# A hybrid encoder step on one core: a pipelined input norm, decay sums made once, and RWKV outputs laid between the steps of a state chain

## What was changed

In `project_pass` there are three x buffers instead of two, and the loops are written out. DVE multiplies tile t+1 before it applies the gain to tile t. The transposes come in halves of four blocks, into three single banks (5, 6, 7) in turn, and the gain is applied half by half. SP loads x when a buffer's tile has been transposed, and ACT no longer waits for the gain. PE makes unit 0's groups between the tiles, each into its own bank of 0 to 4, as soon as the tiles that it needs are there. DVE splits the weights of units 0 and 1 after tiles 1 and 3, and prepares the small vectors after it has copied unit 0. The scratch tile of the squares lies on the place of the output buffers.

In `mixer_pass` `front_head_sums` goes; ACT takes `e_acs` from banks 3 and 4, in two instructions of 64 rows, after the exponentials of `seg` and of the last decays. The transposes of x no longer wait for `e_acs`, but for the copy that empties bank 5. Outputs of the first chunk: heads 0 to 3 after `kv0`, heads 4 and 5 after `rhs1`, heads 6 and 7 after `sa1`; `sa` gets a buffer for each chunk.

```diff
-            with sync.Fori(0, NT // 2 - 1) as i:
-                for j in range(2):
-                    sync.wait_ge(normed, 2 * i + j + 2)
-                    load_x(2 * i + j + 2, j)
...
+            for t in range(XB, NT + 1):
+                sync.wait_ge(turned, 2 * (t - XB) + 2)
+                load_x(t)
...
             for t in range(NT):
-                act.wait_ge(normed, t // 2 * 2 + 1)
-                root(t, t % 2, 16 * (t // 2 + 1), P)
+                root(t, t % XB, 16 * (t // XB + 1), P)
...
-            def norm(t, j, r, t0, back):
+            def scale(t):
+                j, r = t % XB, P if t < NT else TS
                 vec.wait_ge(rooted, t + 1)
                 vec.tensor_scalar(x_in[j][0:r, :], x_in[j][0:r, :], rstd[0:r, j:j + 1], None, MUL).then_inc(normed_at, 1)
...
+            def gained(t):
+                j, r = t % 2, P if t < NT else TS
+                at_least(vec, h_split, t - 1)
+                for half in range(2):
+                    n = 2 * t + half
+                    ks = slice(half * KT // 2, (half + 1) * KT // 2)
+                    vec.wait_ge(turned, n + 1)
+                    src = ps[:, 5 + n % 3, :].rearrange("p (k t) -> p k t", t=P)[:, :, 0:r]
+                    vec.tensor_tensor(h_cols[j][:, ks, 0:r], src, bc(g_col[:, ks], 2, r), MUL).then_inc(normed, 1)
+                vec.wait_ge(normed, 2 * t + 2)
+                vec.tensor_copy(hT[0][:, :, t * P + LEAD:t * P + LEAD + r], h_cols[j][:, :, 0:r]).then_inc(high_made, 1)
...
+            scale(0)
+            for t in range(NT + 1):
+                if t < NT:
+                    scale(t + 1)
+                gained(t)
+                if t in (1, 3):
+                    split(t // 2)
             vec.sem_inc(bank_free, GROUPS)
...
             for u, g in SLOTS:
                 kind, n = units[u]
+                if (u, g) == (1, 0):
+                    vectors_prepared()
...
+                for half in range(2):
+                    n = 2 * t + half
+                    at_least(pe, normed, n - 2)
+                    for k in range(KT // 2):
+                        c = (half * KT // 2 + k) * P
+                        last = pe.transpose(ps[:, 5 + n % 3, k * P:k * P + r], x_in[j][0:r, c:c + P], ident[0:r, 0:r])
+                    last.then_inc(turned, 1)
...
+            pe.wait_ge(lead_made, 2)
+            g = 0
+            for t in range(NT + 1):
+                turn(t)
+                tiles = min(NT, ((g + 1) * N - 1) // P) + 1
+                if t >= min(NT, tiles + 1):
+                    if g == 0:
+                        pe.wait_ge(w_split_made, 1)
+                    pe.wait_ge(high_made, tiles)
+                    pe.wait_ge(h_split, tiles)
+                    early_group(g)
+                    g += 1
...
                 for g in range(GROUPS):
-                    group(u, u % 2, g)
+                    if u:
+                        group(u, u % 2, g)
...
             def front_ssd():
 
-                act.wait_ge(*pe_f.at("head_sums"))
-                f(e_acs[:, :, :], tile_of(5), ACT.Exp, "e_acs")
                 act.wait_ge(*v_f.at("seg_clamped"))
                 f(seg[0:TT, :, :], seg[0:TT, :, :], ACT.Exp, "seg_exp")
                 act.wait_ge(*v_f.at("d_last"))
+                f(d_last[0:TT, 0, :], d_last[0:TT, 0, :], ACT.Exp, "d_last_exp")
+                for h in range(2):
+                    of_half = ps[halves[h], 3:5, 0:4 * TT].rearrange("p b (s t) -> p b s t", s=4)[:, :, h::2, :]
+                    f(e_acs[halves[h], :, :].rearrange("p (b s) t -> p b s t", b=2), of_half, ACT.Exp, f"e_acs{h}")
                 f(tot[:, 0:4], tile_of(3)[:, :, TT - 1], ACT.Exp, "tot0")
                 f(tot[:, 4:8], tile_of(4)[:, :, TT - 1], ACT.Exp, "tot1")
-                f(d_last[0:TT, 0, :], d_last[0:TT, 0, :], ACT.Exp, "d_last_exp")
...
-            def front_head_sums(j, prev):
-
-                if prev:
-                    pe.wait_ge(*a_s.at(f"hv_tok{rows[-1].start}"))
-                    settle()
-                for h in range(HEADS):
-                    row = dt_in[j][0:TT, 1, h:h + 1].broadcast_to([TT, 64])
-                    last = mm(tile_of(5)[halves[h % 2], h // 2, :], row, c["triu"][0:TT, 0:TT])
-                last.then_inc(*pe_f.did("head_sums"))
...
-            def front_x_tok(j):
-                pe.wait_ge(*a_f.at("e_acs"))
+            def front_x_tok(j, prev):
+                if prev:
+                    pe.wait_ge(*a_s.at(f"hv_tok{rows[-1].start}"))
                 pe.wait_ge(*v_f.at("cb"))
...
+                    if k:
+                        outputs_rwkv(k - 1, range(4, 6))
                     pe.wait_ge(*v_s.at(f"rhs{k}_{rows[-1].start}"))
...
                     last.then_inc(*pe_s.did(f"sa{k}"))
+                    if k:
+                        outputs_rwkv(k - 1, range(6, HEADS)).then_inc(*pe_s.did(f"y_rwkv{k - 1}"))
                     pe.wait_ge(*v_s.at(f"sa{k}_{rows[-1].start}"))
...
                     last.then_inc(*pe_s.did(f"kv{k}"))
-                    if k == NCH - 1:
-                        outputs_hgrn()
-                        if more:
-                            front_norm()
...
+                    if k < NCH - 1:
+                        outputs_rwkv(k, range(0, 4))
+                outputs_hgrn()
+                if more:
+                    front_norm()
+                outputs_rwkv(NCH - 1, range(HEADS)).then_inc(*pe_s.did("y_rwkv"))
```

More of the change, by code:

```diff
@@ L229, in project_pass @@
         h_cols = [placed(nc, f"in_h_cols{j}", [P, KT, P], F32, full_at + j * KB4) for j in range(2)]
-        x_in = [placed(nc, f"in_x_in{j}", [P, D_MODEL], F32, full_at + (2 + j) * KB4) for j in range(2)]
-        junk = placed(nc, "in_junk", [P, D_MODEL], F32, full_at + 4 * KB4)
-        assert 5 * KB4 <= 3 * 4 * TALL
-        rstd = sb("rstd", [P, 2])
+        XB = 3
+        x_in = [placed(nc, f"in_x_in{j}", [P, D_MODEL], F32, full_at + (2 + j) * KB4) for j in range(XB)]
+        assert 5 * KB4 <= 4 * (2 * TALL + 1000)
+        rstd = sb("rstd", [P, XB])
         eps = sb("eps", [P, 1])
@@ L291, in project_pass @@
         vectors_made, lead_made, edges_in = sem("vectors_made"), sem("lead_made"), sem("edges_in")
-        x_loaded = [sem(f"x_loaded{j}") for j in range(2)]
+        x_loaded = [sem(f"x_loaded{j}") for j in range(XB)]
         squared, rooted = sem("squared"), sem("rooted")
@@ L539, in _ @@
             assert len(loads) <= 3 * NT
-            root(NT, 0, 16 * (NT // 2 + 1), TS)
+            root(NT, NT % XB, 16 * (NT // XB + 1), TS)
             act.wait_ge(vectors_in, 16 * len(vectors))
@@ L769, in _ @@
                 vec.tensor_copy(part[:, :, 0:LEAD], zeros[:, :, :]).then_inc(lead_made, 1)
-            with vec.Fori(0, NT // 2) as i:
-                for j in range(2):
-                    norm(2 * i + j, j, P, (2 * i + j) * P, 2 * i + 1)
-            norm(NT, 0, TS, TP, NT + 1)
-            split(0)
-            split(1)
-            vec.wait_ge(vectors_in, 16 * len(vectors))
-            vec.tensor_scalar(one_less_mu[:, :], mu[:, :], -1.0, 1.0, MUL, ADD).then_inc(vectors_made, 1)
-            vec.tensor_scalar(conv_w[:, :, 4:10], conv_w[:, :, 4:10], 0.5, None, MUL).then_inc(vectors_made, 1)
@@ L1115, in product, with early_group @@
                 return last
+            def early_group(g):
+                product(ps[:, g, 0:LEAD + N], lambda part, k: w_part[0][part][:, k, :],
+                        lambda part, k: hT[part][:, k, g * N:(g + 1) * N + LEAD]).then_inc(group_done, 1)
             def group(u, j, g):
@@ L1165, in _ @@
             UNROLLED = R_UNIT + 4 * 4
+            pe.wait_ge(lead_made, 2)
+            g = 0
+            for t in range(NT + 1):
+                turn(t)
[7 more added lines that the diff above has]
+                    g += 1
+            assert g == GROUPS
             pe.wait_ge(lru_w_in, 16 * len(lru_blocks))
@@ L1466, in mixer_pass @@
         bv = by_channel("bv")
-        rhs, sa = (sb(n, [P, PAIRS, HEAD]) for n in ("rhs", "sa"))
+        rhs = sb("rhs", [P, PAIRS, HEAD])
+        sa = [sb(f"sa{k}", [P, PAIRS, HEAD]) for k in range(NCH)]
         mt_pt, nt_qt = of_heads("mt_pt", 2 * L), of_heads("nt_qt", 2 * L)
@@ L2063, in outputs_hgrn, with outputs_rwkv @@
                     last.then_inc(*pe_s.did("h_out"))
+                def outputs_rwkv(k, heads):
+                    now = wkv[k % 2]
+                    for h in heads:
+                        hh, q = h % 2, h // 2
+                        o = chunk(ps[halves[hh], 2, q * TT:(q + 1) * TT], k)
+                        mm(o, now[halves[hh], q, :], chunk(kr[j][halves[hh], q, 1, :], k), True, False)
+                        mm(o, sa[k][hrows[hh], q, :], mt_pt[hrows[hh], k, q, L:2 * L], False, False)
+                        last = mm(o, v_tok[hrows[hh], k, q, :], nt_qt[hrows[hh], k, q, L:2 * L], False, True)
+                    return last
                 for k in range(NCH):
@@ L2089, in body @@
```

(17 more changed lines are left out.)

109 lines of the change are left out of this document (45 added, 64 removed), and 2 rows, old and new, of the table STEPS.

## The program it belongs to

```python
h = rms_norm(x, g_pre[l])                  # x: 2048 prompt tokens, 32 sample tokens, width 1024
p = jnp.matmul(h, w_in[l])
xa, ga, pb, gb, xbc, dtr, z, qd, fd, idd, gd = split_last(p, SPLITS)
# four mixers on slices of p: RG-LRU, RWKV-7, Mamba-2 SSD, HGRN2
# RWKV-7, one token of one head:
sa = einsum('bhvk,bhk->bhv', S, -kk_t)
S = S * w_t + sa[..., None] * (kk_t * a_t) + v_t[..., None] * k_t
y = einsum('bhvk,bhk->bhv', S, r_t)
# SSD, per chunk of 64 tokens and head:
acs = jnp.cumsum(dt * A, axis=2)
y = y + einsum('bclhn,bchpn,bclh->bclhp', Ch, hin, jnp.exp(acs))
```

## The kernel as it stood

| what | value |
|---|---|
| median of 3 runs (lowest to highest) | 3610.61 us (3609.66 to 3615.92) |
| the profiled execution | 3616.35 us, of which the profile's span is 3614.6 us |
| PE, DVE, ACT, POOL busy | 88%, 45%, 25%, 9% of the span |
| mean granted clock of PE | 0.953 |

### Profiler output for the unedited kernel

One profiled execution on the slowest core, in us unless ns is written; L12 is line 12 of the kernel. 1 busy time (PEld: TensorE's weight loads), 2 busy tenths in 40 slices (PEclk: granted clock), 3 DMA queues, 4 the chain that ended last, 5 costly groups with the idle time before them and its releaser, 6 DMA issues. The chain is left out here.

```text
span 3614.6 us, 72742 instructions
## 1 busy us (share of the span) xinstructions
PE 3174.1 (88%) x30816; PEld 2750.2 (76%) x30816; DVE 1643.2 (45%) x2516; ACT 915.6 (25%) x1767; POOL 327.2 (9%) x402
## 2 busy tenths in 40 slices
PE   3899999999999997968888888888856799969998
PEld 2799999999999994647777777777742588858887
DVE  5376545566344441425455555545420422244443
ACT  2176544442122220002222222222211211121111
POOL 4000000000000000022122121313120000000000
PEclk9999999999999998989999999999957899979999
DMA  4011222232353225342333242323160333332211
GB/s 104 19 47 38 79 84 89 90 119 70 65 87 107 89 91 214 140 152 56 89 79 89 57 111 57 94 73 93 29 216 23 101 116 116 116 151 70 70 55 56
DMA packets 401266, 325.21 MB, mean 90 GB/s; under 512 B 92560, under 2 KB 367248, under 8 KB 399984
## 3 DMA queue, kind: packets, MB, share of 16 engines
q1 hardware_dynamic: 374272, 304.16, 28.6%
q0 software_dynamic: 4608, 16.78, 1.1%
q10 hardware_dynamic: 22128, 0.35, 0.3%
HBM read 192.77 MB, written 128.48 MB: 89 GB/s over the span
## 5 line engine op out<-in xcount | busy, mean ns | idle before, releaser
L1114 PE MATMUL in_ps<-in_hT_high,in_w_high 128*128 128x420 f32 x2080 | 750.7, 361 | 9.1 <-DVEq L802 9.1
L1114 PE MATMUL in_ps<-in_hT_high,in_w_low 128*128 128x420 f32 x2080 | 735.0, 353 | 0.0
L1114 PE MATMUL in_ps<-in_hT_low,in_w_high 128*128 128x420 f32 x2080 | 734.5, 353 | 0.0
L1114 PEld LDWEIGHTS in_ps<-in_hT_high,in_w_high 128*128 128x128 f32 x2080 | 391.7, 188 | 33.8 <-issue 27.6
L1114 PEld LDWEIGHTS in_ps<-in_hT_low,in_w_high 128*128 128x128 f32 x2080 | 391.1, 188 | 13.0 <-issue 6.4
L1114 PEld LDWEIGHTS in_ps<-in_hT_high,in_w_low 128*128 128x128 f32 x2080 | 391.4, 188 | 7.2
L2990 PE MATMUL mixo_ps<-mixo_w_high,mixo_y_high 128*128 128x512 f32 x512 | 158.7, 391 | 18.4 <-DVE mixo_w_low L2966 18.4
L2158 DVE TENSOR_TENSOR mixp_qi<-mixp_ps,mixp_eye 128x256 f32<-128x256 f32 x160 | 65.4, 421 | 206.9 <-PE mixp_ps L1815 204.9
L2990 PE MATMUL mixo_ps<-mixo_w_high,mixo_y_low 128*128 128x512 f32 x512 | 158.4, 391 | 0.0
L2990 PE MATMUL mixo_ps<-mixo_w_low,mixo_y_high 128*128 128x512 f32 x512 | 158.1, 390 | 0.0
L1715 ACT ACTIVATE mixp_tu_inv<-mixp_ps 128x512 f32<-128x512 f32 (+1 forms) x160 | 88.8, 555 | 271.9 <-PE mixp_ps L1815 270.6
(11 more groups left out here) (592 smaller groups left out, 5977.2 us busy)
## 6 DMA issues: line engine op xcount, KB each, us to landing
pc<-in_outs SPq DMA_DIRECT2D x270, 208.0 KB, 2.0
in_w_tile<-in_w_in_dram SPq DMA_DIRECT2D x52, 512.0 KB, 4.0
mixp_rw_in<-pc SPq DMA_DIRECT2D x16, 1024.0 KB, 6.4
mixo_y_in<-yt SPq DMA_DIRECT2D x16, 1024.0 KB, 6.1
mixp_gate_io<-pc SPq DMA_DIRECT2D x48, 256.0 KB, 3.6
mixp_hg_in<-pc SPq DMA_DIRECT2D x16, 768.0 KB, 6.8
yt<-mixp_gate_io SPq DMA_DIRECT2D x16, 768.0 KB, 4.1
pc<-in_full SPq DMA_DIRECT2D x8, 1040.0 KB, 6.1
```

Source lines behind the costliest of these rows:

```text
L1114: last = pe.matmul(o, left(a, k), right(b, k), start=p is passes[0], stop=p is passes[-1])
```

## On the chip

New time over old: 0.984, so faster.

The changed kernel takes 3555.94 us in the median of 4 runs (3549.23 to 3560.42) against 3613.06 for the kernel before on the same chip, a ratio of 0.984 (95% interval 0.982 to 0.986). The forecast was 3548 with a range of 3527 to 3573.

A forecast was written before the change was run, and what follows sets the result against it. PE was taken to carry the kernel, so changes pay where it stands still or does removable work. Profiled 3616.35 - 40.5 (projection) - 21.7 (mixer) = 3554.2; the profile lay 5.7 above the median, so 3548 us, range 3527 to 3573.

The forecast's parts named there:

- The norm's tiles: Projection's start: one tile costs DVE and POOL 3.8 us against 5.9 before, bounds 2.9 and 5.9.
- each group follows a wait for POOL: Unit 0's product groups: each starts at the slow pace after a wait, so each takes 6.6 us.
- clock rivals: Unit 0's groups: slow throughout, 8.4 us each, 3557 (chance 0.17); or PE stays fast once busy, 3539 (0.13).
- PE is the later one: Cycle of three tiles and one group: PE needs 13.1 us, DVE and POOL 11.4, so PE sets it.
- the 97.1: Projection's start: forecast end of unit 0's last group, 97.1 us against 137.6 before, 40.5 us less.
- Vectors and loads: Projection: x loads stay hidden; the 3.1 us of small vectors hide under unit 1's first group, 4.6 us.
- Decay sums: Mixer: dropping the 64-wide sums and reordering ACT saves 1.27 us a tile, bounds 0 and 1.44.
- the 0.81 of the sum: Mixer, before level 16: the removed sums took 1.03 us of PE but covered 0.22 of a wait, leaving 0.81.
- Outputs: Mixer's state chain: moving half the first chunk's outputs under two PE waits saves 0.12 us a tile.
- filling the gaps leaves the links as long: Mixer's state chain: after DVE's state every link is latency, so the saving is 0.12 us a tile, not 1.2.
- The sum: Whole kernel: projection's start 40.5 us less, mixer 15 x 1.27 + 16 x 0.12 + 0.7 = 21.7 us less.
- Missing instructions: Mixer loop: PE's instruction gaps may fall elsewhere, 13 us either way, so the mixer gains 9 to 34 us.

The follow-up runs named there:

- the projection part alone: The kernel before with only the projection edits (pipelined norm, unit 0's early groups, later vectors), mixer as before: 3600.16 us, 0.993 of the kernel before.
- with the split late: The changed kernel with unit 1's weight split after the sample tile's norm instead of after tile 3: 3554.64 us, 0.980 of the kernel before.

## Review

### Why the prediction was right, and where it was not, step by step

The time lies within the range and on the forecast's side of no change; the terms behind it are not all right.

**The norm's tiles.** 3.8 us forecast, 3.43 measured. The mechanism is the one in the sum, multiplication, subtraction, rounding's tail, but the terms overlap: 0.74 of multiplication, 2.21 from its end to the subtraction's (58.70), 0.48 from there to the next multiplication (59.18). The handover of 0.20 lies under the multiplication, beside which POOL is already waiting, and POOL's row reads 2.80 therefore. Group 0 started 2.9 us sooner than forecast (34.72 against 37.6).

**The groups.** The step "each group follows a wait for POOL", so 6.6 each, held for three of five (6.56 us for the first, 34.72 to 41.28); two ran fast from the start. None was slow throughout, as one of my clock rivals had it, and not all were fast, as the other had it. Group 0's start to group 4's is 48.6 us against 53.0 forecast, 4.4 less. The faster pace of two groups is not what brought that: the cycles that begin with them, 11.82 and 12.28 us, are as long as those that begin with a slow group, 12.31 and 12.19. "PE is the later one" was the wrong step: PE idles in each cycle (1.05 us before group 1, 5.20 before group 4), and so does DVE. Three tiles of DVE and POOL make 10.3 us of a cycle (3 x 3.43). A group stands in PE's queue ahead of the transposes that DVE needs, and of its length only a part shows, 1.8 us in the mean. That is near the 1.7 by which the sum had PE's cycle longer than DVE's (13.1 against 11.4): a term that came out for another reason than the one given. With 2.9 and 4.4 the 97.1 becomes 89.8; 89.71 is measured, and the gain is 47.9 instead of 40.5.

**Vectors and loads** cost nothing, as said: unit 1's first taps stand at 95.18, 5.5 us behind unit 0's last copy, as before (143.04 against 137.65).

**Decay sums.** 1.27 forecast, 1.42 measured in clean tiles. The level-16 wait was 0.15 (0.2 forecast), the level-32 wait 0.69 (1.0): the removed products brought the 0.81 of the sum (sums to level 16: 4.09 us before, 3.28 after), ACT's order 0.6 instead of the 0.46 that the sum leaves for it. Turning it round takes 1.22 away.

**Outputs.** 0.12 forecast, 0.23 measured. The right-hand side's products start 0.13 sooner (8.67 us behind the HGRN state products before, 8.54 after), as forecast. The link behind them is 0.09 shorter (1946.34 to 1948.21, 1887.36 to 1889.14), which the sum did not have; the next kept its length (1.30 and 1.29), as "filling the gaps leaves the links as long" said. The new wait is 0.25 instead of 0.5. The rival I put up afterwards, 1.0 us a tile because the waits vanished from the list, is wrong: a filled wait leaves the list without leaving the chain.

**The sum.** By the clean tiles 15 x 1.42 + 16 x 0.23 = 25.0 us in the mixer, 24.7 in the profile and 21.7 forecast; the sample mixer took 3.7 of it back in missing instructions. That 25.0 and 24.7 agree is partly luck. Summed over 15 tiles of the two profiles, the first stretch went from 175.4 to 154.4 us, as the clean tiles say, but the second, over the chain, from 241.7 to 221.9, 16 more than they say, and the third from 503.6 to 521.7: gaps that lay over the chain before lie behind it now. The projection gave 7.4 more than forecast. The profiled execution, 3549.23, is the fastest of four that spread over 11 us; the forecast took off the 5.7 by which the execution of before lay above its median, and the changed kernel's lies 6.7 below its own. So the median stands 8 us above the forecast although the profile's terms sum to more than it said.

**Missing instructions.** The term was right in kind and too narrow in size. I kept 13 us either way for the gaps; the place of an unchanged loop alone moved 30 us in the projection part alone. In the changed kernel the place happened to be about as good as before (93.4 and 91.7 us of rest), so the sum held. What the changed kernel would lose at the projection part's place no run shows; the one run that moved its loop lost 14 us in the profile and 0.9 in the median.

### What to carry to other kernels

Read a loop by its undisturbed passes before summing it: here the parts agree to 0.01 us a tile between kernels, while one total moved by 20 to 30 us with the place of the code. When a part alone gains less than its rows say, look at what it did not change, and try the same program at another offset before giving the part up. A wait that has vanished from the list is gained only if the chain behind it became shorter; and the next wait (here DVE's order before level 32, 9 to 10 us) is found in the same rows.

### What the runs showed of the hardware

- The same 19,050 matmul records of the mixer took 1007 or 977 us depending on 22 instructions ahead of them. PE was busy for 832.5 or 815.9 us of it, in the ratio of the granted clock, 0.94 and 0.96: with more gaps the clock was lower too.
- TensorE's pace after a pause: in the slow-starting groups 0.35 us a matmul (1.2 GHz of the two levels, by the ratio to 0.19) lasted 4.25 us (34.72 to 38.97), 3.95 (58.85 to 62.80) and 3.3 (83.32 to 86.61), and 6.0 us with the split late (79.41 to 85.42), where the sum took 4.3 for all. Ahead of each of the two groups that began fast PE had waited 1.33 us before its transposes and 1.05 before the group; ahead of those that began slow, 5.34, 2.18 and 5.20 us. The granted clock over the first 112 us reads 0.94.
- The DVE operations here with sources in SBUF alone stand still beside POOL's subtraction, the gain out of PSUM does not: rounding 1.53 us against 0.69, a weight split's second half 3.25 (at 19.23) against 1.23 in the earlier trace rows, the gain 1.28 against 1.23. The Trainium skill (SBUF — State Buffer, Who interferes with whom) calls it an exclusive lock between DVE and GpSimd; the rows agree, POOL's own subtraction included, 2.80 us beside a multiplication and 2.34 alone.
